# Reordering one DMA queue and splitting the compressed keys' norm in the first mixer of a two-layer decode step

**Profile.** The page is one execution under the profiler, slowest core; times in us unless marked ns, Lnnn a source line. Parts: engine busy times, 40 slices in busy tenths (PEclk is TensorE's granted clock), DMA queues, the critical chain, the costliest instruction groups (busy, mean ns, idle before and its releaser), DMA issues.

```text
span 1815.4 us, 35921 instructions
## 1 busy us (share of the span) xinstructions
PE 1733.9 (96%) x15660; PEld 1653.3 (91%) x15660; DVE 804.7 (44%) x1632; ACT 538.4 (30%) x913; POOL 700.6 (39%) x286
## 2 busy tenths in 40 slices
PE   6796999889999999999999999999999999999998
PEld 6795788568887998999999999999999999999998
DVE  5153686223733435645501564443356445024531
ACT  5123565326332133322211222322133222112221
POOL 2200000022323013656543655656555656345641
PEclk9898998999999999999999999999999999999999
DMA  5633420521111002222232222322222221332123
GB/s 137 129 51 69 145 86 13 163 87 47 53 34 49 3 4 74 70 89 75 76 86 95 70 84 73 100 76 88 93 71 94 70 92 55 88 98 89 62 73 94
DMA packets 159421, 140.84 MB, mean 78 GB/s; under 512 B 16186, under 2 KB 154975, under 8 KB 158879
## 3 DMA queue, kind: packets, MB, share of 16 engines
q1 hardware_dynamic: 159262, 138.53, 26.0%
HBM read 132.62 MB, written 10.02 MB: 79 GB/s over the span
## 4 chain that ended last, share of the span: by engine, by line
PE 70%; DVE 0%; POOL 0%; issue 0%; ACT 0%
PE ps L310 60%; PE ps L2068 8%; PE ps L2748 1%; PE ps L2504 0%; PE ps L2740 0%; PE ps L2731 0%; PE ps L2736 0%; PE ps L502 0%; PE ps L2575 0%; PE ps L551 0%; DVE group_norm L3110 0%; PE ps L499 0%; PE ps L500 0%; POOL p_diag L2847 0%; POOL k_by_seq L2837 0%
## 5 line engine op out<-in xcount | busy, mean ns | idle before, releaser
L271 POOL TENSOR_TENSOR w_lo<-w_raw,w_hi 128x2048 fp32r<-128x2048 f32 (+3 forms) x107 | 453.8, 4241 | 768.7 <-ACT w_hi L265 768.6
L310 PE MATMUL ps<-h_hi,w_hi 128*128 128x288 f32 x1792 | 385.2, 296 | 0.0
L310 PE MATMUL ps<-h_lo,w_hi 128*128 128x288 f32 x1792 | 384.4, 295 | 0.0
L310 PE MATMUL ps<-h_hi,w_lo 128*128 128x288 f32 x1792 | 384.4, 295 | 0.0
L265 ACT ACTIVATE w_hi<-w_raw 128x2048 fp32r<-128x2048 f32 (+3 forms) x108 | 188.4, 1744 | 492.6 <-PE ps L310 434.2
L310 PEld LDWEIGHTS ps<-h_hi,w_hi 128*128 128x128 f32 x1792 | 287.4, 188 | 0.3
L310 PEld LDWEIGHTS ps<-h_lo,w_hi 128*128 128x128 f32 x1792 | 287.2, 188 | 0.0
L310 PEld LDWEIGHTS ps<-h_hi,w_lo 128*128 128x128 f32 x1792 | 287.1, 188 | 0.0
L310 PE MATMUL ps<-g_hi,w_hi 128*128 128x288 f32 x704 | 151.6, 296 | 0.0
L310 PE MATMUL ps<-g_lo,w_hi 128*128 128x288 f32 x704 | 151.0, 295 | 0.0
L310 PE MATMUL ps<-g_hi,w_lo 128*128 128x288 f32 x704 | 151.0, 295 | 0.0
(11 more groups left out here) (510 smaller groups left out, 2944.5 us busy)
## 6 DMA issues: line engine op xcount, KB each, us to landing
w_raw<-in_ffn_up SPq DMA_DIRECT2D x44, 1024.0 KB, 5.1
w_raw<-in_ffn_down SPq DMA_DIRECT2D x16, 768.0 KB, 4.7
w_raw<-in_w_in_odd SPq DMA_DIRECT2D x12, 1024.0 KB, 5.2
w_raw<-in_ffn_down SPq DMA_DIRECT2D x16, 640.0 KB, 4.5
w_raw<-in_w_in_even SPq DMA_DIRECT2D x7, 1024.0 KB, 5.4
w_raw<-in_w_in_even SPq DMA_DIRECT2D x6, 872.0 KB, 10.0
BT<-rv SPq DMA_DIRECT2D x8, 520.0 KB, 3.6
seg<-in_cache_cmp_kv SPq DMA_DIRECT2D x32, 128.0 KB
```

What stands on the lines that cost most here:

```text
L271: pool.tensor_tensor(slab_view(wlo[slot], st), slab_view(raw[slot], st), slab_view(whi[slot], st).bitcast(F32), ALU.subtract).then_inc(w_l ...
L310: last = pe.matmul(ps[:, bank + 2 * j + half, 0:HT], w[slot][:, c:c + 128], x[:, xs + t, half * HT:(half + 1) * HT], start=(t == 0 and n = ...
```

**Timings so far.**

| what | us |
|---|---|
| median of 3 runs | 1813.48 (1810.36 to 1816.89) |
| the profiled execution's own time | 1817.19 |
| its span in the trace | 1815.4 |
| TensorE matmul busy | 1733.9 (96%) |
| VectorE busy | 804.7 (44%) |
| GpSimd busy | 700.6 (39%) |
| ScalarE busy | 538.4 (30%) |

**Task.**

```python
def compress(k, pe, w1, w2):
    b, t = k.shape[:2]
    ...
    seg = k[:, :m * CMP_STRIDE].reshape(b, m, CMP_STRIDE, NSA_KV, HEAD_DIM)
    part = jnp.einsum('bmjgd,rjde->rbmge', seg, w1r)
    hid = jnp.einsum('jd,jde->e', pe, w1) + part[0, :, 0:nc]
    for r in range(1, r_n):
        hid = hid + part[r, :, r:r + nc]
    return jnp.einsum('bnge,ed->bngd', jax.nn.gelu(hid), w2)
...
    kc = rms_norm(compress(k_cmp, pe[0], w1[0], w2[0]), kn_cmp)
    vc = compress(v_cmp, pe[1], w1[1], w2[1])
...
    z = jnp.einsum('btd,de->bte', h, P['w_in_even'][li])
    ...
    q, k_c, v_c, k_s, v_s, k_w, v_w, gates, z_rwkv = jnp.split(z, offs, axis=-1)
    q = rms_norm(q.reshape(b, t, NSA_HEADS, HEAD_DIM), P['q_norm'][li])
    k_s = rms_norm(kvh(k_s), P['k_norm'][li, 1])
    k_w = rms_norm(kvh(k_w), P['k_norm'][li, 2])
    ...
        def paged(pool):
            rows = pool[pt, li]
            return rows.reshape(b, past, 2, NSA_KV, HEAD_DIM).astype(h.dtype)
```

**Patch.** On SyncE's queue, slabs 3 and 4 are issued ahead of the first group of sixteen pages (before, slab 3 came behind them, and slab 4 behind two weights and the pages), the first group's page numbers are read ahead of the waits, and the second group's page numbers are read before the wait for the fourth slab's columns and the stores behind it. In the compressed keys' norm, ScalarE's square root moves from behind the fourth set of segments to behind the fifth, VectorE's scaling from behind the fourth to behind the sixth, the three transposes of the normed keys from ahead of the values' hidden products to between the two groups of them, and on VectorE the low halves of the prompt's keys go ahead of those of the compressed keys. No work is added or removed.

```diff
--- before.py
+++ after.py
@@ -1131,29 +1131,30 @@
                                 row_load(rows_st[l][n][44 * h:44 * h + 44, :],
                                          a["state_ffn_conv"][2 * n + h, l].rearrange("k (c p) -> (k c) p", p=128))
                     sp.wait_ge(pt_in, 16)
-                    sp.wait_ge(xs_ready, 5)
-                    sp.wait_ge(xt_ps, 10)
-                    load_pages(sp, 0, page_numbers(sp, 0))
+                    pages = page_numbers(sp, 0)
                     sp.wait_ge(h_lo_ready, 10)
+                    load_slab(sp, st_nsa, 0, 3, 2)
 
                     def bcast(dst, src, off, n):
                         sp.dma_start(dst, bass.AP(src.tensor, off, [[0, 128], [1, n]])).then_inc(n_in, 16)
                     bcast(gains[:, 0, :], a["q_norm"], 0, HD)
                     bcast(gains[:, 1, :], a["k_norm"], HD, HD)
                     bcast(gains[:, 2, :], a["k_norm"], 2 * HD, HD)
-                    load_slab(sp, st_nsa, 0, 3, 2)
+                    load_slab(sp, st_nsa, 0, 4, 2)
+                    sp.wait_ge(xs_ready, 5)
+                    sp.wait_ge(xt_ps, 10)
+                    load_pages(sp, 0, pages)
                     for kv in range(2):
                         sp.dma_start(w2[:, kv, :], a["phi_w2"][0, kv]).then_inc(c_in, 16)
                         sp.dma_start(pe_rows[:, kv, :], a["phi_pe"][0, kv].rearrange("(i j) d -> i (j d)", j=2)).then_inc(c_in, 16)
                     sp.dma_start(gain_c[:, :], bass.AP(a["k_norm"].tensor, a["k_norm"].offset, [[0, 128], [1, HD]])).then_inc(c_in, 16)
                     load_w1(sp, 0)
-                    load_slab(sp, st_nsa, 0, 4, 2)
                     load_slab(sp, st_nsa, 0, 5, 2)
                     sp.wait_ge(rv_sb, 4)
                     sp.dma_start(rv_dram, rv[:, :]).then_inc(rv_out, 16)
+                    pages = page_numbers(sp, 1)
                     sp.wait_ge(zq_taken, 4)
                     kv_out(sp, 512, o["cmp_p"][0, 0], o["cmp_s"][:, 0].rearrange("b t k g d -> b t (k g d)"), raw_out)
-                    pages = page_numbers(sp, 1)
                     sp.wait_ge(w_lo_ready, 6)
                     load_pages(sp, 1, pages)
                     sp.wait_ge(raw_out, 16 * 9)
@@ -1320,6 +1321,7 @@
                             act.wait_ge(c_done, 1)
                             act.activation(kcn[:, 0:2, :], ps[:, 6, 0:256].rearrange("p (a b) -> p a b", a=2), ACT.Square)
                             act.activation(kcn[0:32, 2, :], ps[0:32, 6, 256:384], ACT.Square).then_inc(kc_sq, 1)
+                        if n == 4:
                             act.wait_ge(kc_ms, 1)
                             act.activation(kcs[:, 0:2, :], kcs[:, 0:2, :], ACT.Sqrt)
                             act.activation(kcs[0:32, 2, :], kcs[0:32, 2, :], ACT.Sqrt).then_inc(kc_sq, 1)
@@ -1483,6 +1485,12 @@
                             pe.wait_ge(hid_ready, 2)
                         pe.wait_ge(w1_in, 16 * (kv + 1))
                         for gg in range(2):
+                            if kv == 1 and gg == 1:
+                                pe.wait_ge(kc_ready, 2)
+                                for nt in range(3):
+                                    rws = rows_of[nt]
+                                    last = pe.transpose(ps[:, 7, 128 + 128 * nt:128 + 128 * nt + rws], kcn[0:rws, nt, :], ident[0:rws, 0:rws])
+                                last.then_inc(kc_t, 1)
                             n = 289 - gg
                             for i in range(16):
                                 last = pe.matmul(ps[:, 4 + gg, 0:n], w1[:, i, :], KTc[:, gg, i % 8, i // 8:i // 8 + n],
@@ -1513,11 +1521,6 @@
                     outputs(0)
                     segments(4)
                     segments(5)
-                    pe.wait_ge(kc_ready, 2)
-                    for nt in range(3):
-                        rws = rows_of[nt]
-                        last = pe.transpose(ps[:, 7, 128 + 128 * nt:128 + 128 * nt + rws], kcn[0:rws, nt, :], ident[0:rws, 0:rws])
-                    last.then_inc(kc_t, 1)
                     pe.wait_ge(n_done, 3)
                     pe.wait_ge(ev_d, 12)
                     pe.wait_ge(ev_a, 12)
@@ -1730,6 +1733,7 @@
                             dve_chain(dve, dve.tensor_reduce(kcs[0:32, 2, :], kcn[0:32, 2, :].rearrange("p (g d) -> p g d", g=2), AX.X, ALU.add))
                             dve.tensor_scalar(kcs[:, 0:2, :], kcs[:, 0:2, :], 1.0 / HD, EPS, ALU.mult, ALU.add)
                             dve.tensor_scalar(kcs[0:32, 2, :], kcs[0:32, 2, :], 1.0 / HD, EPS, ALU.mult, ALU.add).then_inc(kc_ms, 1)
+                        if n == 5:
                             dve.wait_ge(kc_sq, 2)
                             dve.reciprocal(kcs[:, 0:2, :], kcs[:, 0:2, :])
                             dve_chain(dve, dve.reciprocal(kcs[0:32, 2, :], kcs[0:32, 2, :]))
@@ -1745,6 +1749,15 @@
                             scaled(32, 2, 3).then_inc(kc_ready, 1)
                             dve.wait_ge(kc_ready, 2)
                             dve.nop().then_inc(kc_taken, 1)
+                    def k_lows():
+                        for n in range(2):
+                            dve.wait_ge(q_ev, 5 + n)
+                            for g in range(2):
+                                for half in range(2):
+                                    rows = slice(64 * half, 64 * half + 64)
+                                    last = dve.tensor_tensor(k_mv[n][1][g][rows, :], ps[64 * g:64 * g + 64, n, :], k_mv[n][0][g][rows, :].bitcast(F32), ALU.subtract)
+                            last.then_inc(k_low, 1)
+                    k_lows()
                     dve.wait_ge(kc_t, 1)
                     dve.tensor_copy(kcT[:, :], ps[:, 7, 128:128 + 288]).then_inc(kc_copied, 1)
                     dve.wait_ge(kc_copied, 1)
@@ -1756,13 +1769,6 @@
                         for half in range(2):
                             last = dve.tensor_tensor(kc_mv[1][g][64 * half:64 * half + 64, :], src, kc_mv[0][g][64 * g:64 * g + 64, :].bitcast(F32), ALU.subtract)
                     last.then_inc(kc_low, 1)
-                    for n in range(2):
-                        dve.wait_ge(q_ev, 5 + n)
-                        for g in range(2):
-                            for half in range(2):
-                                rows = slice(64 * half, 64 * half + 64)
-                                last = dve.tensor_tensor(k_mv[n][1][g][rows, :], ps[64 * g:64 * g + 64, n, :], k_mv[n][0][g][rows, :].bitcast(F32), ALU.subtract)
-                        last.then_inc(k_low, 1)
 
                     def masked_max(u):
                         h, qt, s = u // 4, u % 4, u % 2
```

**Forecast.** The prediction took TensorE's waits in the first 210 us, governed by the second page group's issue, as the bound; 17.2 + 2.3 = 19.5 us saved, the rest shifting whole, gave 1794 us, range 1789 to 1800.

**After the run.** The edit saved 0.73% of the run time.

| what | before | after |
|---|---|---|
| median, us | 1812.29 (17 runs, 1807.0 to 1816.89) | 1796.99 (17 runs, 1791.14 to 1809.26) |
| ratio after to before | | 0.9927, 95% interval 0.9909 to 0.9946 |
| the profiled execution's own time | 1817.19 | 1792.6 |
| its span | 1815.4 | 1790.8 |

By the medians 15.3 us are gained, by the ratio 13.2 us (9.8 to 16.5).

The account below looks back on a forecast made before the run.

Parts of the forecast that it names:

- The main cause: First 210 us: the second page group's issue decides when segments go on; pages issued and landing 16 to 18 us earlier.
- Slab 3's wait goes, but not to the end by itself: TensorE's 10.8 us wait goes; it arrives some 13 us earlier but still waits about 13 us for the second pages.
- Slab 5's low half at 95 to 98 us: GpSimd's subtraction for slab 5, limited by its load landing behind the first pages, ends then; second pages go 16 to 18 us earlier.
- The way to the other side: Slab 5 lands some 20 us later than thought, second pages go out no earlier, time 1815 us; slower given 0.01.
- The 9.6 us of page numbers, "now done before the wait": SyncE's reads between last output store and second pages, moved before the wait for the fourth slab's columns; 9.6 us.
- 2.3 us from the split norm: Compressed keys' norm: splitting it takes perhaps 2.3 of TensorE's 2.9 us wait for VectorE's segment copies off the path.
- The sum of 19.5 us: Total gain predicted for the stretch up to 210 us: 17.2 us plus 2.3 us from the norm.
- the rest should shift as a whole: After the first 210 us, the remainder is carried by TensorE and should move earlier by the full gain, 19.5 us.

**Why the prediction was right in its main cause, wrong on the page numbers and too large in its size.**

**The main cause.** The kernel became 15.3 us faster by the medians (1812.29 to 1796.99 us, ratio 0.9927, 0.9909 to 0.9946) because the second group of sixteen cache pages is issued 16 to 19 us earlier, at 95.23 and 98.57 us in two traces instead of 114.15 in the trace before. With the whole change in place, but that one group of loads held back to 111.66 us, the kernel took as long as before (0.9999, 0.9973 to 1.0025). The prediction named this cause. The edit that brings most of it is the issue of slabs 3 and 4 (blocks of the first projection's weights, counted from 0) ahead of the first sixteen pages: alone, with page numbers and norm as before, it gave 0.9899 (0.9842 to 0.9957).

**Slab 3's wait goes, but not to the end by itself: right.** The prediction said that TensorE would come to the second pages some 13 us earlier and still wait about 13 us for them. The wait for slab 3 (10.8 us) vanished, TensorE came 14.1 us earlier, and the wait for the pages was 12.7 us, in a second trace 10.6 us. With the pages held back, TensorE waited 30.8 us there and nothing was gained.

**Slab 5's low half at 95 to 98 us: right in time, but it did not release the pages.** The prediction took the second pages to leave when GpSimd had subtracted to make the low half of slab 5, the last of this projection, at 95 to 98 us; that frees the memory they land in. It was ready at 94.3 us, and at 96.5 us in a second trace. As predicted, its load came behind the first pages and its landing ended ScalarE's wait to round it (6.26 us in the first trace); TensorE never waited for it. But the pages left 0.9 and 2.1 us after the low half, when SyncE had issued the last store. That the estimate gave the pages' issue so closely is luck. The way to the other side, slab 5 some 20 us later, did not come: in five traces with slabs 3 and 4 first its low half was ready at 94.3 to 98.7 us. Its issue, which takes 0.4 us for slabs 3 and 4, took 17.0 to 23.3 us in these.

**The 9.6 us of page numbers, "now done before the wait": wrong.** The prediction took a place earlier in the program for a place earlier in time. The reads of the second group's page numbers, 9.6 us on SyncE, stand behind slab 5's issue, which in the new order ends only at 79.5 us or later; they then end at 91 to 96 us and hold the stores of the fourth slab's columns, which were ready at 86.80 us in the first trace. So SyncE has the same work between slab 5's issue and the second pages in either order: from the end of the one to the start of the other it took 15.8, 15.4 and 15.5 us with the numbers early, and 15.3 us with the numbers behind the stores. The early numbers can win only what the queue would else wait for these columns. As an estimate from the times of each trace, from the end of the store ahead of the numbers to the last copy of the columns, that is 5.3 us in the first trace of the whole change (81.53 to 86.80 us) and about 1 us in two others, not the 8.9 by which the old queue was late; in the trace with the numbers late the queue did not wait for the columns at all. In the old order, where the columns came only at 99.4 us, moving the one line that reads the numbers did bring the pages 10.2 us forward. The two parts of the queue's change overlap: slabs 3 and 4 alone, ahead of the first pages, moved the first scores by 13.6 us, the numbers alone by 8.4 us, and both together, without the norm, by 13.9 us. In time, the slabs alone gave 0.9899 (0.9842 to 0.9957), the numbers alone 0.996 (0.9935 to 0.9985), both 0.9916 (0.9887 to 0.9945).

**2.3 us from the split norm: not shown.** TensorE's wait of 2.9 us for VectorE's copies behind the norm of the compressed keys did become one of 1.1 us, but the split norm alone gave 0.9995 (0.9971 to 1.0019). A gain of 2 us lies within that interval, and so does none.

**The sum of 19.5 us, 17.2 for the earlier pages and 2.3 for the norm: too large.** The first masked scores behind this stretch came 19.0 and 20.2 us earlier than in the trace before, which is the predicted sum; in time it is 15.3 us. Two things can lie between. First, the waits were read from an execution of 1817.19 us, 4.9 us above the median of the kernel whose time they were taken from. The same old queue order, run with only the norm changed, shows 3.9 us of waiting for slab 3 in place of 10.8 and second pages at 106.16 us in place of 114.15, in an execution 9.5 us below its median. The wait that the change removes is thus itself a quantity that changes from execution to execution, and the trace before caught a large one. (The second trace of the changed kernel had luck of its own: its pages left only 15.6 us earlier than in the trace before, but landed in 28.9 us instead of 34.6.) Second, "the rest should shift as a whole" does not hold to better than 5 us: of the shift at the scores, 19.0 us became 24.4 at the end of one trace and 20.2 became 15.1 in the other, in stretches whose instructions are the same. What differs there is TensorE's mean granted clock: the same 129 matmuls took 30 us at 0.77 before and 26 us at 0.93 in the first trace, and another 167 or 168 took 30 us at 0.94 before and 34 us at 0.75 in the second. Among the 17 executions of the changed kernel the three shortest had a mean clock of 0.985 to 0.987 and took 1791 to 1793 us, and the five longest 0.977 to 0.980 and 1804 to 1809 us. How much each of the two takes of the missing 4 us is not settled by the runs.

In the wait for the pages the granted clock was 0.50, the lower level of 1.2 GHz (kernel before, 138 to 148 us, without a matmul), and behind that wait the segments still ran at a mean of 0.63 before (149 to 156 us), and after at 0.74 (131 to 138 us) in one trace and 0.50 (128 to 135 us) in the other; the stretch from the landing to the scores took 53.1 us in the one and 54.8 us in the other. The Trainium skill ("TensorE: Matmul & The Clock Gate", "Part 1: The HAM clock gate") says that the throttled state is the default, that activity releases it, and that the number of matmuls run before that differs from run to run. The traces agree: between 170 and 184 us of the first trace, with TensorE busy for 13.82 of 14 us, the clock was 1.00.

**Why the pages are slow enough to matter.** Sixteen loads of 128 KB, 2 MB, need 28.9 to 36.3 us from the first issue to the landing. In the kernel before, with little else on the queue, the DMA engines were busy 0.49 of the time and moved 59 GB/s between 138 and 148 us. A page goes to 8 partitions, and the trace's records of its packets (16384 bytes, about 2.03 us each) have eight in flight at a time for 19.6 of the 22.3 us from 126.4 to 148.7 us. The Trainium skill ("DMA: Bandwidth & Descriptors", "Why a DMA increments its semaphore by 16 and not by 1") says that a transfer is spread over the largest number of engines up to 16 that divides the slowest dimension of both sides, which is 8 for a page. The eight packets in flight and the busy share of about one half agree with it; a page load of another shape was not tried.

**What to carry to other kernels.**

When several waits stand in a row on one engine, find the one that ends last and ask what releases it: here two waits of 10.8 and 17.1 us were one delay, the late issue of a transfer, and with the first wait gone but the transfer still late, the second grew to 30.8 us. On an in-order queue, moving work such as the reads of page numbers ahead of a wait helps only where the queue would else stand idle in that wait; look at what the issue before it takes (17 to 23 us here, behind sixteen page loads and a large weight), not only at the program order. Take the size of a wait on contended transfers from several traces, or set it beside how far the profiled execution lies from the median.

**What the runs showed of the hardware that was not expected.**

- Issuing slab 3 or 4 ahead of the sixteen page loads took 0.38 to 0.41 us, and issuing slab 5 behind them and a large weight 17.00, 20.99, 21.42, 22.58 and 23.30 us, in five traces with the same order up to there. What the issue waits for was not tried.
- The time from the issue of the second pages to their landing varied from 28.9 to 36.3 us with the same loads.
- Slab 5's subtraction on GpSimd took 6.54 us in the first trace after, and 3.92 us before. It overlaps there with two multiplications on VectorE (90.53 to 97.04 us) that took 6.51 us together, and 2.89 us before, where they ran while GpSimd was idle. In the kernel before it was a small scaling on VectorE (128x40) that took 3.75 us beside the subtraction (101.54 to 105.29 us), and 0.18 us in the first trace after. What the two engines share was not tried.
